# Closings of a two-layer diffusion step: the mean before the gate's multiplication, the squares spread out, a weight split and a modulation sum moved behind the diagonal

**Profiler page.** The page is one execution under the profiler, slowest core; times in us unless marked ns, Lnnn a source line. Parts: engine busy times, 40 slices in busy tenths (PEclk is TensorE's granted clock), DMA queues, the critical chain, the costliest instruction groups (busy, mean ns, idle before and its releaser), DMA issues.

```text
span 2419.6 us, 30515 instructions
## 1 busy us (share of the span) xinstructions
PE 2332.6 (96%) x12167; PEld 1826.3 (75%) x12167; DVE 1514.9 (63%) x2090; ACT 1054.8 (44%) x1404; POOL 82.1 (3%) x139
## 2 busy tenths in 40 slices
PE   6999999999999999999999999899999999999997
PEld 2766666678888887777776777677888888888886
DVE  3455754477677755555446757776877765555555
ACT  2432343344343444444434357744444444445443
POOL 2000000000000000000000011000000000000000
PEclk9999999999999999999999999999999999999999
DMA  8899887877777667777786977646767656555652
GB/s 306 305 335 334 314 318 270 313 262 259 247 278 250 238 196 262 262 261 256 260 291 216 326 247 248 209 163 215 269 221 239 197 178 193 193 191 183 208 192 105
DMA packets 306110, 593.21 MB, mean 245 GB/s; under 512 B 21008, under 2 KB 21264, under 8 KB 305712
## 3 DMA queue, kind: packets, MB, share of 16 engines
q1 hardware_dynamic: 300016, 576.91, 69.4%
q0 software_dynamic: 5952, 14.36, 1.9%
HBM read 587.76 MB, written 3.42 MB: 244 GB/s over the span
## 4 chain that ended last, share of the span: by engine, by line
PE 86%; DVE 5%; DMA 4%; ACT 2%; issue 1%; SPq 1%; POOL 0%; DVEq 0%; ACTq 0%; POOLq 0%
PE bank L725 23%; PE bank L715 15%; PE bank L717 14%; PE bank L716 14%; PE bank L727 11%; PE bank L662 5%; DVE w_lo L1350 2%; DMA raw<-in_w_ada 2%; PE bank L869 1%; PE bank L700 1%; DMA raw<-in_w_att_in 1%; DMA bias_rows<-in_b_ada 1%; ACT w_hi L1046 1%; PE bank L742 1%; DMA raw<-in_w_att_out 1%
## 5 line engine op out<-in xcount | busy, mean ns | idle before, releaser
L1350 DVE TENSOR_TENSOR w_lo<-raw,w_hi 128x1024 fp32r<-128x1024 f32 x712 | 864.0, 1222 | 415.1 <-ACT w_hi L1046 411.3
L1046 ACT ACTIVATE w_hi<-raw 128x1024 fp32r<-128x1024 f32 x712 | 744.0, 1055 | 780.2 <-PE bank L727 323.0
L725 PE MATMUL bank<-xt,w_hi 128*128 128x512 f32 x2560 | 915.3, 402 | 11.0 <-DVE w_lo L1350 9.6
L727 PE MATMUL bank<-xt,w_lo 128*128 128x256 f32 x2560 | 719.0, 281 | 0.0
L715 PE MATMUL bank<-w_hi,xt 128*128 128x512 f32 x1568 | 623.2, 397 | 19.1 <-DVE w_lo L1350 17.1
L716 PE MATMUL bank<-w_lo,xt 128*128 128x512 f32 x1568 | 612.7, 391 | 0.0
L717 PE MATMUL bank<-w_hi,xt 128*128 128x512 f32 x1568 | 612.6, 391 | 0.0
L725 PEld LDWEIGHTS bank<-xt,w_hi 128*128 128x128 f32 x2560 | 482.9, 189 | 158.3 <-issue 25.9
L727 PEld LDWEIGHTS bank<-xt,w_lo 128*128 128x128 f32 x2560 | 485.7, 190 | 0.5
L715 PEld LDWEIGHTS bank<-w_hi,xt 128*128 128x128 f32 x1568 | 295.2, 188 | 142.3 <-issue 50.1
L717 PEld LDWEIGHTS bank<-w_hi,xt 128*128 128x128 f32 x1568 | 295.2, 188 | 62.9
(11 more groups left out here) (192 smaller groups left out, 942.4 us busy)
## 6 DMA issues: line engine op xcount, KB each, us to landing
raw<-in_w_ff SPq DMA_DIRECT2D x512, 512.0 KB, 4.7
raw<-in_w_ada SPq DMA_DIRECT2D x344, 512.0 KB, 6.8
raw<-in_w_att_in SPq DMA_DIRECT2D x72, 512.0 KB, 5.4
raw<-in_w_rec_in SPq DMA_DIRECT2D x64, 512.0 KB, 6.1
R<-in_w_ada SPq DMA_DIRECT2D x80, 256.0 KB, 5.5
raw<-in_w_att_out SPq DMA_DIRECT2D x32, 512.0 KB, 6.4
raw<-in_w_rec_out SPq DMA_DIRECT2D x32, 512.0 KB, 4.3
gain_rows<-in_g_post_mix POOLq DMA_DIRECT2D x8, 256.0 KB, 5.0
```

The costliest lines, as they stand in the source:

```text
L725: nc.tensor.matmul(ps[m][:, :], w_hi[:, h, k, m * P:(m + 1) * P], xt[:, c, :], start=(begin and k == 0), stop=False)
L727: mm = nc.tensor.matmul(ps[m][:, 0:NG * T], w_lo[:, h, k, m * P:(m + 1) * P], xt[:, c, 0:NG * T], start=False, stop=(end and k == 1))
L1046: nc.scalar.activation(w_hi[:, n % NSPLIT, :, :], raw[:, T4.p % NRAW, 2 * q:2 * q + 2, :], ACT.Copy)\
L1350: V.tensor_tensor(w_lo[:, n % NSPLIT, :, :], raw[:, T4.p % NRAW, 2 * q:2 * q + 2, :], w_hi[:, n % NSPLIT, :, :].bitcast(fp32), ALU.subtrac ...
```

**Old kernel.**

- time, median of 3 runs (lowest, highest): 2421.76 us (2418.97, 2423.07)
- profiled execution: span: 2419.6 us; no time beside the span is listed for it
- TensorE matmul busy: 2332.6 us, 96%
- VectorE busy: 1514.9 us, 63%
- ScalarE busy: 1054.8 us, 44%
- GpSimd busy: 82.1 us, 3%
- HBM read: 587.76 MB, 244 GB/s over the span
- chain that ended last: PE 86%, DVE 5%, DMA 4%, ACT 2%

**Task.**

```python
hp = rmsnorm(yp, g_pre_mix[layer]) * (1 + scm_p) + shm_p     # the same for the latent tokens (hs, ys)
op = mixer(hp)
yp = yp + gm_p * rmsnorm(op, g_post_mix[layer])
hp = rmsnorm(yp, g_pre_ffn[layer]) * (1 + scf_p) + shf_p
yp = yp + gf_p * rmsnorm(ffn(hp, w_ff1[layer], w_ff2[layer]), g_post_ffn[layer])
# rmsnorm(x, g) = x * rsqrt(mean(x * x) + EPS) * g;  ffn(h) = square(max(h @ w1, 0)) @ w2
# the shifts, scales and gates are slices of silu(cond) @ w_ada[layer] + b_ada[layer]
```

**Change tried.** In the closings VectorE now forms the mean of a group's squares before it multiplies the last block by the gate; it adds the first piece of the first group's residual before it splits the next section's first two weight halves, and the second piece before the second group's mean. ScalarE squares the first piece of `x` between the two groups' last blocks, and splits the next section's third weight half (index 2) between the squares of group 0 and those of group 1; the fourth comes behind them. On VectorE the split of half 2 leaves `norm_scale` and moves into `norm`, and the modulation sum (`ada_sum_out`) moves behind the diagonal.

```diff
@@ ScalarE: closing @@
                 token_out(T4, 0)
                 split_early(ahead, 0, 2)
+                squares_of_x(n, 0, 1)
                 token_out(T4, 1)
-                squares_of_x(n, 0)
-                squares_of_x(n, 1)
-                split_early(ahead, 2, 4)
+                squares_of_x(n, 1, 2)
+                split_early(ahead, 2, 3)
+                squares_of_x(n, 2, 4)
+                split_early(ahead, 3, 4)
@@ ScalarE: squares_of_x @@
-            def squares_of_x(n, g):
-
-                for k in range(2 * g, 2 * g + 2):
-                    c = k - 2 * g
+            def squares_of_x(n, k0, k1):
+
+                for k in range(k0, k1):
+                    g, c = k // 2, k % 2
@@ VectorE: token_mean @@
                 out_done.add(T4.m)
+                dve.wait_ge(out_read_act, ACT_READS[T4.sum] + g + 1)
+                mean_of(ssq, slice(g, g + 1))
                 dve.wait_ge(ada_fin, gate_of(T4))
                 token_out(T4, g)
-                mean_of(ssq, slice(g, g + 1))
@@ VectorE: closing @@
                 token_mean(name, 0)
+                residual(n, 0, PIECES[:1])
                 split_early(ahead, 0, 2)
-                residual(n, 0, PIECES[:1])
+                residual(n, 0, PIECES[1:])
                 token_mean(name, 1)
-                residual(n, 0, PIECES[1:])
                 residual(n, 1, PIECES)
+                norm_scale(n)
                 ada_sum_out(NORM_FILL[ahead])
-                norm_scale(n, ahead, 2)
-                norm(n, gain, ahead, 3)
-
-            def norm_scale(n, ahead, h):
+                norm(n, gain, ahead, 2)
+
+            def norm_scale(n):
 
                 dve.wait_ge(ssq_ready, 4 * (n + 1))
                 mean_of(ssq_x, slice(0, NG))
-                if ahead:
-                    split_early(ahead, h, h + 1)
                 dve.wait_ge(rstd_ready, NORM_RSTD(n))
```

More of the change, by code:

```diff
@@ L1275, in _ @@
             nc.scalar.activation(lam_t[:, 1, :], lam_t[:, 0, :], ACT.Exp, scale=-1.0).then_inc(lam_exp, 1)
-            squares_of_x(0, 0)
-            squares_of_x(0, 1)
+            squares_of_x(0, 0, 4)
             split_early("att_in_0", 0, 1)
@@ L1815, in _ @@
             ada_rows_out(0)
-            norm_scale(0, None, 0)
+            norm_scale(0)
             ada_store(0)
```

**Outcome.** Change in run time: +0.21%.

The changed kernel takes 2426.52 us (median of 13 runs, 2421.38 to 2432.70) against 2421.76 us (13 runs beside it, 2418.74 to 2424.55): a ratio of 1.0021, 95% interval 1.0013 to 1.0029. It is slower by about 5 us. The profiled execution took 2422.61 us with a span of 2420.8 us, one of the quicker of the 13.

The account below looks back on a forecast made before the run. In each closing TensorE was held to wait for the diagonal. A net +0.8 us per closing, +2.4 us for three, and about -0.6 us at the program's end summed to +1.8 us: 2423.5 us, range 2417.5 to 2428.5.

Parts of the forecast that it names:

- this wait and its bounds: First closing: ScalarE's split of half 2 needs the half landed, between 485.07 (-0.4 us net) and 487.65 (+2.1 us net).
- end the squares 1.8 us later: First closing: split of 1.0 us and two squares of 1.1 us each end near 489.5 in place of 487.65.
- 1.0 us won by taking VectorE's split out of the way of the diagonal: Each closing: the weight split on VectorE held the diagonal back by about 1.0 us; removing it gives -1.0 us.
- the landing of the half: First closing: weight half 2, issued at 481.64 behind a modulation tile's transfer, estimated to land near 486.3.
- the way to a slower end: Closings: first residual piece precedes the splits freeing the ring's slot; a later landing makes +2.1 us or more each, about 2428 us.
- The split and the two squares: ScalarE in a closing: the split takes 1.0 us and the two squares 1.1 us each.
- The end of the program: At the very end the gate's multiplication of 0.69 us moves beside the inverse root, about -0.6 us.
- VectorE's split of that half inside the norm: VectorE's split of half 2 falls into its waits inside the norm and should cost nothing.
- the net: Per closing: -1.0 us from the removed split and +1.8 us from later squares give +0.8 us; three closings +2.4 us.
- The likeliest case: Whole kernel: no change beyond 0.2%, chance 0.62, against 0.13 for faster and 0.25 for slower.

**Why the prediction held in its range and was short in its sum.**

**The main cause.** The change is slower because ScalarE splits the next section's third weight half in front of the squares of group 1, and this half has not landed then: ScalarE waited 4.44 us for it in the first closing, with the residual done at 484.09 and the squares started at 487.21. With that one split put back behind the squares, and all else as changed, the kernel took 2415.71 us, 0.26% faster than the kernel before; with that one split moved early in the kernel before, and nothing else, it took 2427.43 us, 5.3 us slower by the medians. The move costs some 11 us in the changed kernel (+4.8 us with it, -6.4 us without it, each against the kernel before timed beside it), and the rest of the change is worth about 6 us.

**The mechanism was right.** The prediction named this wait and its bounds: the half's transfer stands behind that of a modulation tile, and it would end the squares 1.8 us later, against 1.0 us won by taking VectorE's split out of the way of the diagonal. The timeline shows each of these steps, if not at these sizes. The Trainium skill says in "TensorE: Matmul & The Clock Gate" (table of the specifications) that ScalarE's queue is strict FIFO. The trace agrees: with x ready at 484.09, no square passed the waiting split before 487.21.

**The size was short, and the term that was mis-sized is the landing of the half.** The prediction put it near 486.3 in the first closing, 5.8 us behind the start of the closing, and carried that over to the changed kernel. For the kernel before the estimate was good: the half was issued at 481.64, 1.13 us behind the start, and the trace gives 4.7 us from issue to landing in each of the three closings, 5.8 us behind the start. In the changed kernel the issue comes 1.13 us behind the start too, but the transfer took 5.8, 5.6 and 5.1 us, and ScalarE took the half up 6.95, 6.76 and 6.22 us behind the start, 6.64 on the mean, 0.84 us later than the sum had it. For that one transfer in the first closing the trace has, before and then after:

```profile
DMA to landing us min/median/max: 4.7/4.7/4.7
```

```profile
DMA to landing us min/median/max: 5.8/5.8/5.8
```

**What made the landing late.** The modulation tile's two halves go ahead of it in the same queue, into slots that VectorE's splits of halves 0 and 1 free, and the new order puts these splits behind the first residual piece. The modulation tile's halves were issued in the first closing, before and after, at

```profile
478.95 1.73 SPq L507 DMA_DIRECT2D raw<-in_w_ada  x2
```

```profile
478.33 1.50 SPq L507 DMA_DIRECT2D raw<-in_w_ada  x2
```

The first of them goes 1.56 us ahead of the closing's start before and 0.97 us ahead of it after (in the other two closings 1.57 and 1.56 us before, 1.07 and 1.06 us after). TensorE took up the second of them 4.56, 4.60 and 4.58 us behind the start before, and 5.69, 5.17 and 4.94 us after. In the first closing the later issue does not account for all of that: the first half went 0.59 us later and the second was taken up 1.13 us later, and what slowed the transfers by the rest stays open. In the two profiled kernels with VectorE's old order the third weight half was there 5.8 us behind the start in five of six closings and after 6.6 us in the sixth; in the three with the new order it was 6.2 to 7.0 us in nine closings. The prediction named this as the way to a slower end and left it out of its sum. VectorE's new order was not run by itself, so its share is read from these traces, by one profile of each kernel.

**The sum with the measured terms.** The squares ended 2.85, 2.67 and 2.11 us later behind the start than before, 2.5 on the mean, where 1.8 was said; from their end to the first turn it took 0.9 us less, where 1.0 was said. So the closings grew by 1.65 us on the mean, in place of 0.8 us. With the landing 0.84 us later and all else as it stood, the prediction's own sum gives +4.3 us, and the measured difference is 4.8 us.

**The other terms held.** The split and the two squares followed each other at 0.96 to 1.04 us, where 1.0 and 1.1 us were said. The end of the program gained 0.67 us, where 0.6 was said. VectorE's split of that half inside the norm was to cost nothing: from the first turn to the next section's first weight product the three closings took 23.73 us in all before and 23.51 us after, so no cost of it shows there.

**What the sum did not contain.** It forecast the net and did not say what the same change is worth without its one bad move. The earlier means, residuals and diagonal shorten a closing from 9.9 to 7.7 us, 2.2 us each, when the squares follow the residual (measured with the split put back behind them). In the changed kernel all of that was covered by the wait.

**The likeliest case.** No change beyond 0.2% was held likeliest; the measured +0.21%, interval 0.13 to 0.29%, lies on that bound, on the slow side, inside the stated range.

**What to carry to other kernels.**

An instruction moved ahead on an engine that runs its queue in order carries its wait with it: ask when its operand lands, not how long it runs. Work fed by a transfer belongs behind the work whose operands are already on the chip, unless the transfer is known to have landed at that point, and an instruction of 1.06 us cost about 3.9 us per closing here. Where several moves are made at once, time the one that brings a new wait by itself: it hid a gain of 6 us from the others here.

**What the runs showed of the hardware that was not expected.**

In the closings, GpSimd's inverse root of one column (L560) takes 0.54 to 0.57 us alone and beside VectorE's multiplication of an accumulation bank by the gate, and 1.54 to 1.55 us beside the residual, which reads two tensors from the on-chip buffer; for two columns it takes 0.69 to 0.70 us alone or with a weight split that starts 0.5 us behind it, and 1.60 to 1.61 us where the weight split, which reads two as well, was under way already. In the first closing of the kernel before, the residual and the root of group 1 are

```profile
482.29 1.28 DVE L1529 SCALAR_TENSOR_TENSOR x<-gate,small,x 128x1024 f32<-128x1024 f32 x1
482.43 1.54 POOL L560 TENSOR_TENSOR small<-small 128x1 f32<-128x1 f32 x1 [4.79 <-DVE small L1513]
```

and in that of the changed kernel the gate's multiplication and the root:

```profile
480.81 0.69 DVE L1376 TENSOR_TENSOR gate<-bank,gate 128x512 f32<-128x512 f32 x1
480.97 0.54 POOL L560 TENSOR_TENSOR small<-small 128x1 f32<-128x1 f32 x1 [5.20 <-DVE small L1514]
```

With the split moved early in the kernel before, VectorE's split came to lie beside the two-column root (1.61 us), and the diagonal started 1.64 us behind the root's start. In the kernel before it started 1.64 us behind it as well, where the root was short (0.69 us) and the diagonal waited for a split that began later. The Trainium skill states in "GPSIMD Engine Reference" (Key points) that GpSimd shares its SBUF interfaces with VectorE, with contention for VectorE instructions that have two SBUF inputs. These durations agree. The new order on VectorE therefore also shortened the root of group 1 in the closings, from 1.54 to 0.54 us in the first.

In the closings of the changed kernel, where TensorE waited longer, the granted clock averaged 0.76, 0.80 and 0.87, against 0.94 to 0.97 in those of the kernel before; part of the stage was granted the lower of the two levels (1.2 and 2.4 GHz). The length of the closing alone does not set it: with two splits ahead of the squares the closings were longer still, 13.0 to 13.1 us, and the granted clock averaged 0.86 to 0.87. A half of a modulation tile took 1.59 us in the first closing of the changed kernel, where it had taken 1.05 us in the kernel before. TensorE then stood idle for 4.55 us until the first turn, so it cost nothing at that place.
